# Late clearing of semaphores, and four steps of the retention's rotation moved to GpSimd

**Profile.** The page is one execution under the profiler, slowest core; times in us unless marked ns, Lnnn a source line. Parts: engine busy times, 40 slices in busy tenths (PEclk is TensorE's granted clock), DMA queues, the critical chain, the costliest instruction groups (busy, mean ns, idle before and its releaser), DMA issues. The chain is left out here.

```text
span 2674.8 us, 29322 instructions
## 1 busy us (share of the span) xinstructions
PE 2274.5 (85%) x12064; PEld 1571.5 (59%) x12064; DVE 821.4 (31%) x1566; ACT 393.6 (15%) x859; POOL 6.1 (0%) x11
## 2 busy tenths in 40 slices
PE   8999876656556666666899999999999999999998
PEld 4786732111111111111788886888888888678887
DVE  4753631000010000000543267531034415753001
ACT  2203110000000000000200145210010004441000
POOL 0000000000000000000000000000000000000000
PEclk9999988887888778877999999999999999999999
DMA  9643789999999999999986321096458833106430
GB/s 374 234 173 151 292 354 427 427 428 428 428 427 428 428 429 428 428 428 425 387 307 223 128 92 64 19 367 246 147 214 308 305 133 111 71 2 252 147 121 16
DMA packets 74908, 721.62 MB, mean 270 GB/s; under 512 B 8624, under 2 KB 11696, under 8 KB 13232
## 3 DMA queue, kind: packets, MB, share of 16 engines
q1 hardware_dynamic: 74800, 720.09, 66.5%
HBM read 719.01 MB, written 1.05 MB: 269 GB/s over the span
## 5 line engine op out<-in xcount | busy, mean ns | idle before, releaser
L1629 PE MATMUL bank<-pool 128*128 128x256 f32 x2720 | 595.1, 380 | 6.2 <-ACT pool L1556 6.2
L1629 PEld LDWEIGHTS bank<-pool 128*128 128x128 f32 x2720 | 515.7, 190 | 81.6 <-issue 12.3
L1220 PE MATMUL bank<-pool,moe_x_cur 128*32 128x512 f32 x1792 | 272.5, 743 | 154.9 <-DMA pool<-in_w_expert 154.9
L1661 PE MATMUL bank<-trunk_proj,pool 128*128 128x256 f32 x1408 | 306.4, 379 | 0.0
L1661 PEld LDWEIGHTS bank<-trunk_proj,pool 128*128 128x128 f32 x1408 | 266.6, 190 | 36.6 <-issue 0.8
L1220 PEld LDWEIGHTS bank<-pool,moe_x_cur 128*32 128x32 f32 x1792 | 55.3, 123 | 357.7 <-DMA pool<-in_w_expert 251.7
L1235 PE MATMUL bank<-pool,moe_hidT 128*32 128x512 f32 x896 | 149.5, 801 | 89.2 <-DMA pool<-in_w_expert 85.7
L1387 DVE TENSOR_TENSOR moe_hid<-bank,moe_silu 128x512 f32<-128x512 f32 x16 | 11.1, 692 | 448.7 <-ACT moe_silu L1343 448.7
L1848 PE MATMUL bank<-pool 128*128 128x256 f32 x672 | 148.1, 380 | 0.0
L1235 PEld LDWEIGHTS bank<-pool,moe_hidT 128*32 128x32 f32 x896 | 28.7, 130 | 199.3 <-DMA pool<-in_w_expert 139.5
L1848 PEld LDWEIGHTS bank<-pool 128*128 128x128 f32 x672 | 127.3, 190 | 19.9 <-issue 2.6
(11 more groups left out here) (588 smaller groups left out, 2123.2 us busy)
## 6 DMA issues: line engine op xcount, KB each, us to landing
pool<-in_w_expert SPq DMA_DIRECT2D x168, 2048.0 KB, 35.7
pool<-in_w_ff SPq DMA_DIRECT2D x132, 1024.0 KB, 6.7
pool<-in_w_ada SPq DMA_DIRECT2D x66, 1024.0 KB, 5.8
moe_more<-in_w_expert SPq DMA_DIRECT2D x23, 2048.0 KB, 34.0
pool<-in_w_in SPq DMA_DIRECT2D x40, 1024.0 KB, 4.9
pool<-in_w_mod SPq DMA_DIRECT2D x24, 1024.0 KB, 7.4
pool<-in_w_out SPq DMA_DIRECT2D x10, 1024.0 KB, 10.5
pool<-in_small SPq DMA_DIRECT2D x2, 2560.0 KB, 13.4
```

The lines of the kernel that those rows point to most:

```text
L1220: mm = pe.matmul(ps[b][quarter[g], :], x_cur[:, u], w[:, b, g], start=u == 0, stop=u == up_panels - 1)
L1629: mm = pe.matmul(self.ps[p % 3][:, j * T:(j + 1) * T], w[:, j * KD + k], self.hT[:, k], start=k == 0, stop=k == KD - 1)
L1661: mm = pe.matmul(self.ps[3 + q % 2][:, 0:T], w, x[:, k], start=k == 0, stop=k == nk - 1)
```

**Old kernel.**

| | before |
|---|---|
| time, median of 3 (lowest to highest) | 2680.59 us (2679.92 to 2684.7) |
| the profiled execution's own time | 2676.57 us |
| its span | 2674.8 us |
| PE busy | 2274.5 us (85%) |
| DVE busy | 821.4 us (31%) |
| ACT busy | 393.6 us (15%) |
| POOL busy | 6.1 us, 11 instructions |
| mean DMA rate | 270 GB/s |
| granted TensorE clock, mean | 0.928 |

**Reference program.**

```python
def rotary(t, positions):
    ...
    t1, t2 = t[..., : d // 2], t[..., d // 2:]
    return jnp.concatenate([t1 * cos - t2 * sin, t2 * cos + t1 * sin], axis=-1)

def retention_mixer(z, positions, log_rate, gn_g):
    q, k, v, gate = split_cols(z, [RET_WIDTH] * 4)
    q = rotary(q.reshape(B, S, H, d), positions)
    k = rotary(k.reshape(B, S, H, d), positions) * (d ** -0.5)
    ...

def second_block(x, ...):
    for l in range(DEPTH_2):
        x = x + 0.5 * g1 * swiglu(h, w_ff1_in[l], w_ff1_out[l])
        ...
        mixed = jnp.concatenate([o_a, o_b, o_c], axis=-1) @ w_out[l]
        x = x + g2 * mixed
        ...
    return rms_norm_2(x) * final_norm_g
```

**Patch.** A stage marked late no longer runs a clearing block. Its semaphores are kept, and GpSimd sets them back inside the block of the next stage that calls for it, or the next clearing block that is left does. Nine stages are marked: front, project_in, attention, project_out, mixer, both moe stages (the outer one has no semaphores), and last and trunk. Of the twelve clearing blocks four are left: first, first_layer, between and whole; those of first and whole now clear more semaphores. Of the six rotation steps, the two by the sine, which read PSUM, stay on VectorE between the attention's units; the four others go to GpSimd, beside the attention, in both layers. ScalarE waits for them once, ahead of its copies of the solver.

```diff
+    def clear_late(self, pool):
+        for sems, held in Stage.late_ones:
+            for s in sems:
+                pool.sem_clear(s)
+            self.cleared.append(held)
+        Stage.late_ones = []
...
     def __exit__(self, kind, value, trace):
-        if kind is None and self.sems:
-            with self.nc.Block() as block:
...
+        for held in self.cleared:
+            held.close()
+        if self.late:
+            Stage.late_ones.append((self.sems, self.held))
+        else:
+            sems = self.sems + [s for late, _ in Stage.late_ones for s in late]
+            if kind is None and sems:
+                with self.nc.Block() as block:
+                    @block.gpsimd
+                    def _(pool):
+                        for s in sems[0::5]:
+                            pool.sem_clear(s)
...
-    with Stage(nc, "attention") as st:
+    with Stage(nc, "attention", late=True) as st:
...
         with st.block() as block:
+            @block.gpsimd
+            def _(pool):
+                st.clear_late(pool)
...
             for n in range(4):
                 x_out(n)
+            sc.wait_ge(by_cos, 4)
             for n in range(steps):
                 sc.wait_ge(t1_made, n + 1)
...
             def rotate(n):
-                j = n % 2
-                x, to = ret_x[:, 2 * j:2 * j + 2], turned_x[:, 2 * j:2 * j + 2]
-                wide = lambda a: a.unsqueeze(1).broadcast_to([P, 2, T])
-                if n < 2:
-                    ve.wait_ge(swapped, 2)
-                    ve.tensor_tensor(to, ps[6 + j].rearrange("p (a b) -> p a b", b=T), wide(tables[:, 0, 1]), MUL)\
-                        .then_inc(by_sin, 1)
-                elif n < 4:
-                    ve.tensor_tensor(x, x, wide(tables[:, 0, 0]), MUL).then_inc(by_cos, 1)
-                else:
-                    ve.wait_ge(by_cos, j + 1)
-                    ve.wait_ge(by_sin, 2)
-                    ve.tensor_tensor(x, x, to, ADD).then_inc(by_cos, 1)
+                ve.wait_ge(swapped, 2)
+                ve.tensor_tensor(ret_turned(n), ps[6 + n].rearrange("p (a b) -> p a b", b=T), wide(tables[:, 0, 1]), MUL)\
+                    .then_inc(by_sin, 1)
...
-                if 1 <= u < 7:
+                if 1 <= u < 3:
                     rotate(u - 1)
...
+        def gpsimd_beside(pool):
+            pool.wait_ge(swapped, 2)
+            for j in range(2):
+                pool.tensor_tensor(ret_pair(j), ret_pair(j), wide(tables[:, 0, 0]), MUL).then_inc(by_cos, 1)
+            pool.wait_ge(by_sin, 2)
+            for j in range(2):
+                pool.wait_ge(by_cos, j + 1)
+                pool.tensor_tensor(ret_pair(j), ret_pair(j), ret_turned(j), ADD).then_inc(by_cos, 1)
...
                 @block.gpsimd
                 def _(pool):
                     enter.gpsimd(pool)
+                    mixed.gpsimd_beside(pool)
                     mixed.gpsimd(pool)
```

More of the change, by code:

```diff
@@ L271, with __init__ @@
     count = 0
-    def __init__(self, nc, name):
+    late_ones = []
+    def __init__(self, nc, name, late=False):
         Stage.count += 1
-        self.nc, self.name = nc, f"{name}_{Stage.count}"
+        self.nc, self.name, self.late = nc, f"{name}_{Stage.count}", late
     def __enter__(self):
-        self.stack, self.sems = ExitStack(), []
+        self.stack, self.held, self.sems, self.cleared = ExitStack(), ExitStack(), [], []
         return self
@@ L284, in sem @@
     def sem(self, name):
-        self.sems.append(self.stack.enter_context(self.nc.semaphore(f"{self.name}_{name}")))
+        self.sems.append(self.held.enter_context(self.nc.semaphore(f"{self.name}_{name}")))
         return self.sems[-1]
@@ L297, in __exit__, with _ @@
     def __exit__(self, kind, value, trace):
-        if kind is None and self.sems:
-            with self.nc.Block() as block:
[L300 to L323, removed]
+        for held in self.cleared:
[10 more added lines that the diff above has]
+                            pool.sem_clear(s)
+                    @block.sync
+                    def _(sp):
+                        for s in sems[1::5]:
+                            sp.sem_clear(s)
+                    @block.tensor
+                    def _(pe):
+                        for s in sems[2::5]:
+                            pe.sem_clear(s)
+                    @block.scalar
+                    def _(sc):
+                        for s in sems[3::5]:
+                            sc.sem_clear(s)
+                    @block.vector
+                    def _(ve):
+                        for s in sems[4::5]:
+                            ve.sem_clear(s)
+            for _, held in Stage.late_ones:
+                held.close()
+            Stage.late_ones = []
+            self.held.close()
         self.stack.close()
@@ L601, in project_in @@
                consts_here, branch, spec):
-    with Stage(nc, "project_in") as st:
+    with Stage(nc, "project_in", late=True) as st:
         h = hT[:, :, 0:T]
@@ L951, in project_out @@
                 final_g, t, cond, kv, spec, ctx_h):
-    with Stage(nc, "project_out") as st:
+    with Stage(nc, "project_out", late=True) as st:
         buffers = [extra[:, at * T:(at + n) * T].rearrange("p (a b) -> p a b", b=T) for at, n in ((0, 4), (4, 1), (5, 1), (6, 3))]
@@ L1148, in moe @@
     head = 4
-    with Stage(nc, "moe") as st:
+    with Stage(nc, "moe", late=True) as st:
         e1 = st.sb("e1", [P, NT, E])
@@ L2590, in front @@
     streams = ((xT, hT[:, :, 0:T]), (ctxT, hT[:, :, T:2 * T]))
-    with Stage(nc, "front") as st:
+    with Stage(nc, "front", late=True) as st:
         spectrum = Spectrum(st, c, ps, cst, I["small1"][:, 0:SM1["router"][0]], vec, spec)
@@ L2777, in first_block @@
         expert_loaded = [st.sem(f"expert_loaded{u}") for u in range(8)]
-        with Stage(nc, "mixer") as mx:
+        with Stage(nc, "mixer", late=True) as mx:
             spec = mx.sb("spec", [P, 5, 512])
@@ L2798, in first_block @@
                         expert_loaded, v("final_g"), t, cond, kv, spec, hT[:, :, T:2 * T])
-        with Stage(nc, "moe") as s2:
+        with Stage(nc, "moe", late=True) as s2:
             place = s2.sb("place", [P, E, T])
@@ L3436, in vector @@
             ve.tensor_tensor(rwkv_mix, y, bonus, ADD)
+        ret_pair, ret_turned = (lambda j: ret_x[:, 2 * j:2 * j + 2]), (lambda j: turned_x[:, 2 * j:2 * j + 2])
+        wide = lambda a: a.unsqueeze(1).broadcast_to([P, 2, T])
+        def gpsimd_beside(pool):
[6 more added lines that the diff above has]
+                pool.tensor_tensor(ret_pair(j), ret_pair(j), ret_turned(j), ADD).then_inc(by_cos, 1)
         def gpsimd(pool):
@@ L3446, in __init__ @@
         self.tensor_beside, self.scalar_beside = tensor_beside, scalar_beside
+        self.gpsimd_beside = gpsimd_beside
 def mixer_buffers(tr, ring, mix):
@@ L3494, in second_block @@
     small = ring[:, MIX_COLS:]
-    with Stage(nc, "trunk") as tr:
+    with Stage(nc, "trunk", late=True) as tr:
         proj = tr.sb("proj", [P, 24, T])
@@ L3582, in _ @@
                     enter.gpsimd(pool)
+                    mixed.gpsimd_beside(pool)
                     mixed.gpsimd(pool)
-        with Stage(nc, "last") as st:
+        with Stage(nc, "last", late=True) as st:
             buffers = dense_buffers(st)
```

**After the run.** Run time stayed within half a per cent, down by 0.38%.

| | before | after |
|---|---|---|
| time, median of 6 runs each (lowest to highest) | 2681.06 us (2679.92 to 2684.73) | 2670.72 us (2669.03 to 2672.87) |
| the profiled execution's own time | 2676.57 us | 2669.44 us |
| its span | 2674.8 us | 2667.6 us |
| POOL busy | 6.1 us, 11 instructions | 18.9 us, 19 instructions |
| granted TensorE clock, mean | 0.928 | 0.934 |

The ratio is 0.9962, with a 95% interval of 0.9952 to 0.9973: faster by about 10 us.

The account below looks back on a forecast made before the run. Stops between stages and, in the latent attention, VectorE's pace (TensorE next) were taken as limits. Gains of 5.5 + 0.7 + 1.3 + 3.6 = 11.1 us, less one, gave 2670.5 us, between 2666 and 2677.

Parts of the forecast that it names:

- Clearing blocks, first block: Between front and moe: five removed clearing blocks save about 1.1 us of each 2.3 us TensorE gap, 5.5 us in all.
- Clearing blocks behind the experts' stage (moe) and at the end: moe's block merges into that of first, 0.7 us; at the program's end three blocks become one, 1.3 us.
- One microsecond off for the weight stream: One us taken off the 11.1 us sum for what the experts' weight stream and other waits keep.
- Late clears cost nothing: GpSimd's late clears run beside the stages' work and should cost nothing.
- The rotation: Latent attention: four steps off VectorE are worth 1.3 to 2.7 us a layer, taken as 1.8 us, 3.6 us for both.
- The way in which the forecast said the time could end on the other side: GpSimd hinders VectorE, each layer loses 3 us; weight stream swallows gains ahead; about 2685 us; chance of slower 0.03.

**Why the prediction was right in its total and wrong in a step.**

The forecast was 2670.5 us, the time is 2670.72 us. That they agree to 0.2 us is luck: the clearing was worth more than forecast, the rotation less than nothing, and the two misses cancelled.

**Clearing blocks, first block.** The prediction took 1.1 us for each of five removed blocks (a meeting of the engines and the clears), 5.5 us. The gaps at the entries to project_in, the attention, project_out and moe fell from 1.61, 1.93, 0.87 and 2.24 us to 0.3 us each, 5.4 us. That step was right in mechanism, and in size for the sum. The share by stage was uneven: project_in's block cost 1.6 us and the attention's 0.6 us. With the removed blocks put back empty the four gaps were 0.64, 0.65, 0.98 and 0.96 us, so one meeting is 0.33 us of it and most of the rest of the two largest is the clears.

**Clearing blocks behind the experts' stage (moe) and at the end.** The prediction took 0.7 us for the first, which merges into the next block, and 1.3 us for the end. VectorE's wait for the block behind moe fell from 2.51 to 2.26 us, 0.25 us, and the tail behind the last output DMA from about 5.6 to 4.6 us, 1.0 us. Both terms were too large.

**One microsecond off for the weight stream.** Nothing of the kind shows: the expert stage began 7.1 us earlier than before, and TensorE's wait for the last expert weights ended 7.3 us earlier (1256.38 against 1263.66 us).

**Late clears cost nothing.** Confirmed: GpSimd's 150 clears of 44 ns run beside the stages, and the gaps behind them are 0.3 us.

**The rotation: this step failed.** The prediction took 1.8 us of gain a layer for four rotation steps of 0.68 us taken from VectorE, and in the forecast itself nothing for what GpSimd's four steps do to VectorE. The relief was sized well: with GpSimd's steps cut to two of the 256 columns the stretch from the attention's first reduction on VectorE to TensorE's first product with the values is 1.74 us shorter in each layer (its units then follow each other by 0.79 us, and not by the 1.07 us that the prediction read off later units), and the kernel took 2662.51 us. But with the full steps that stretch is 10.5 and 10.25 us against 10.4 us before, and 1.9 us more are lost ahead of it, because two groups of VectorE steps take 1.57 and 1.88 us in place of 0.69 and 0.87 us while GpSimd multiplies. With the rotation alone the kernel took 2682.08 us against 2680.94 us before (ratio 1.0001, 0.9992 to 1.001), no gain where 3.6 us were forecast. The way in which the forecast said the time could end on the other side, GpSimd hindering VectorE at the memory they share, is what happened to this half, with 1.9 us lost ahead of the attention in each layer in place of the 3 us a layer it named.

The Trainium skill says in "SBUF — State Buffer", section "Who interferes with whom", that a VectorE instruction with two SBUF inputs, or one in a two-port mode, and a GpSimd instruction that reads SBUF can't run together: the one that comes second waits until the first has ended. The traces agree: the step from two SBUF tiles and the scalar_tensor_tensor from two SBUF tiles were stretched beside GpSimd, as was the SBUF-to-SBUF scaling (1.06 us for 0.35), while the reductions from PSUM kept their 0.41 us.

**What made up for it.** By the medians late clearing alone took 2668.64 us, 12.3 us below the kernel before, where the forecast gave 7.5 us to it. Of this the traces show 5.4 + 0.25 + 1.0 = 6.7 us in gaps. A further 1.5 to 1.9 us is in the expert stage, from its first matmul to its last product: it was shorter by that in the four traces with late clearing, and between 0.2 us shorter and 0.9 us longer in two others without, all against the first trace of before. Most of it is TensorE's level in the last 16 matmuls with expert weights: they took 3.56 us at a granted clock of 0.50 in the kernel before and 1.92 us at 1.00 in the one after, and the level was the upper one there in all four traces with late clearing and the lower one, for most of them, in all three without. Whether late clearing puts the level there or chance did is not shown. The rest of the 12.3 us is not taken apart. Runs of one kernel differ by as much: the 21 runs of the kernel before went from 2676.39 to 2683.38 us, and its two profiled executions, 2676.57 and 2678.53 us, both lie under the median of 2680.94 us.

So the main cause of the 10.3 us is the eight clearing blocks less, and the largest part that the traces show is at the four entries between the stages of the first block (6.65 us of gaps down to 1.23). Some 4 us of what late clearing alone gained are not traced to a place. The rotation's half adds 2.1 us (2670.72 against 2668.64 us by the medians, with intervals that overlap) and is better left out as it stands. Whether it would pay with GpSimd's multiplications held back until VectorE's two-input steps are done was not tried.

**What to carry to other kernels.**

Where stages are separated by a block that only resets semaphores, count its gap in the trace: here 0.9 to 1.9 us each, of which 0.3 us stayed with the stage's own block end and another 0.33 us was the bare meeting of the second block, and let an idle engine do the resetting inside the next stage. Before moving a step to GpSimd, look at what VectorE runs at that moment, and also at the moment at which the step's wait is first met: here a GpSimd step out of SBUF beside a VectorE step with two SBUF inputs was not parallel work (1.57 us in place of 0.69 us). To price such a move, run it once with the moved steps cut to a few columns; the difference between that run and the full one (here 8.2 us) holds the contention, and with it whatever TensorE's level does differently.

**What the runs showed of the hardware.**

- GpSimd's add of 128x512 took 1.26 to 1.33 us where VectorE's took 0.68 us, and its multiplications, among VectorE's two-input steps, 1.78 to 2.11 us. The Trainium skill, "GPSIMD Engine Reference", section "Engine selection", puts GpSimd at about twice VectorE's time for two-input elementwise work; 1.26 against 0.68 us agrees.
- Small steps on GpSimd have a cost of their own: two of 128x4 took 0.87 us together, the other two 0.35 us.
- Setting back a semaphore took 44 ns on GpSimd and 56 ns on TensorE's sequencer, 0.13 us from one to the next in the latter.
- TensorE's granted clock falls in different places in two traces of one kernel. The attention's part behind the first product with the values took from 12.8 us (1.00 in its first 3.5 us) to 14.65 us; in the kernel before, with 14.34 us, its first 3.5 us had 0.57, after a stretch of 5.24 us in which TensorE had been busy for 2.66 us.
- The same 16 matmuls of 128x512 with expert weights took 3.56 us at a granted clock of 0.50 and 1.92 us at 1.00.
